# Decoder step on 8 cores: the last stage's programs joined to the chunk stage's block, and its weights and x loaded behind the last factors

## The chip, the cores and the metric

The kernel runs on the 8 cores of one Trainium2 chip, one program with each core's own inputs. A time is the device time, in microseconds, of the slowest core. Each core has a TensorE (matrix products, here in fp32), a VectorE, a ScalarE and a GpSimd, which work side by side and wait for one another through semaphores, and a SyncE, which issues the transfers between HBM and the on-chip memory.

## The reference

One layer of a hybrid decoder for a prompt of 1024 tokens (cut over the cores, 128 own tokens each) and 8 samples of 4 tokens (one per core). What matters here is the end of the layer:

```
o_rw, rw_state_new = rwkv7_group(p_rw, ...)          # recurrent heads
x = x + concatenate([o_rw, o_mla]) @ w_o              # mix
x = x + memory_attn(rmsnorm(x), mem_k, mem_v)         # w_mq, softmax over 256 memories, w_mo
f, conv_new = conv_ffn(rmsnorm(x), conv_prev, ...)    # w_up (1024 x 5632), 3-tap convolution, gate, w_down
y = rmsnorm(x + f)
```

`rwkv7_group` ends with a mean and a variance over each head's outputs, a gain and a bias, a bonus from r, k and v, and a gate `sigmoid(gd) @ g2`. The recurrence itself goes over the tokens in order.

## The kernel before

`program` runs stage after stage. A stage is a `Block`: for each engine one program, written out by hand, in which waits on semaphores set the order. At a block's end every engine branches out, and `K.recycle` (L194) lets GpSimd clear the semaphores of the stage (L196) and puts a barrier of all engines behind it (L198). SyncE takes part in that barrier too, so whatever SyncE still issues or waits for holds all engines there.

**The chunk stage** (`rwkv_chunk_stage`, L1483; block from L1868) computes the recurrence in chunks of 64 tokens, 16 for the prompt and one more (number `G` = `NCH` = 16) for the sample. A chunk needs factors (`dve_factors`: `rc_KR` and `rc_BK`, made from `kk`, `rw_a`, `rw` and exponentials), products of them, six levels of a triangular inverse that pass from TensorE to ScalarE (`act_level`, L1672) and VectorE (`dve_level`, L1743), the solution and the new state `rc_S`. GpSimd makes the first term of each inverse (`pool_first_terms`, L1766) and scales the old state (`pool_old_state`, L1772). The factors of chunk c+1 are made during chunk c, so the last factors (chunk 16) are made at the start of chunk 15; `kk` and `rw_a` are read no more behind them. The block ends with the sample: `pe_sample_outputs` (L1830) makes its outputs, and `dve_sample_ends` adds up the sample state (semaphore `ns_done`) and copies the outputs into `y` (L1865, `new_o_taken`).

In this block SyncE loads three early weights (`W_next.load`, L2067) and the sample's old state (L1885), then waits for the prompt's new state and writes it (L1888), waits for `ns_done` and writes the sample's (L1891), and at last waits until the prompt's state has been written (`k.out["state"]`). The same block's programs begin with those of two earlier stages (`sample_of`, `prep_of`), whose semaphores are `k.sample` and `k.prep` (called `before`).

**The last stage** (`post_stage`, L2073) holds ten weight slots of 512 KB: three early ones, which are filled during the chunks, and seven late ones, which lie where `kk` and `rw_a` lay. It goes through 90 weights in order (8 of w_o, 8 of w_mq, 8 of w_mo, 44 of w_up, 22 of w_down); `W.load` of weight i waits until weight i - 10 has been multiplied. It begins with products of `y` with a matrix of ones per head (L2186, means), of the squares of the attention's outputs (L2190), of `rk` (L2194, bonus), of the centred squares (L2198, variance) and with g2 (L2205, gate). VectorE opens with two memsets and four products `rk` (L2398 to L2402), centres (L2405) and makes `mix` (L2413, L2429). Then follow the products with w_o (L2211): the attended half of six weights first, then the recurrent half, which needs the last `mix`. SyncE's order here: late weight 0, g2, x, late weights 1 to 6, the cached keys and values, and then the reloads.

Of the kernel before, what the change touches and what calls it, by code (L numbers as in the profile page):

```python
# [1482 lines left out]
def rwkv_chunk_stage(k, c, b, kk, W_next, sample_of, prep_of):  # L1483
# [24 lines left out]
    with ExitStack() as ctx:  # L1508
# [359 lines left out]
        with nc.Block() as block:  # L1868
            @block.sync
            def _(sp):  # L1870
# [23 lines left out]
            @block.gpsimd  # L1894
            def _(pool):
                sample_of[1](pool)
                prep_of[1](pool)
                pool.wait_ge(before["made"], all_values)
                pool.memset(St[:, :, :], 0.0).then_inc(S["s_ready"], 4)
                pool.wait_ge(S["masks"], 16)  # L1900
                pool_first_terms(pool, 0, 0)
                pool_first_terms(pool, 0, 1)
                for c_ in range(NCH):
                    if c_ + 1 == G:
                        pool.wait_ge(S["masks1"], 16)
                    pool_first_terms(pool, c_ + 1, 0)
                    pool_old_state(pool, c_)
                    pool_first_terms(pool, c_ + 1, 1)

            @block.tensor  # L1910
            def _(pe):
# [49 lines left out]
                pe_sample_outputs(pe)  # L1961

            @block.scalar
            def _(act):
# [32 lines left out]
                act_samples(act)  # L1997

            @block.vector
            def _(dve):  # L2000
# [48 lines left out]
                dve_sample_ends(dve)  # L2049

# [22 lines left out]
def post_stage(k, W):  # L2073
# [13 lines left out]
    with ExitStack() as ctx:  # L2087
        x = k.sb(ctx, "x", [P, DK, TO])
        h = k.sb(ctx, "h", [P, DK, TO])
        sq_at = k.here()  # L2090
        sq = k.sb(ctx, "sq", [P, DK, TO])
        M = k.sb(ctx, "mix", [P, DK, TO])
        f = k.sb(ctx, "row_factor", [P, TO])
        g2 = k.sb(ctx, "g2", [P, 512])
        hid_at = k.here()
        hid = k.sb(ctx, "hidden", [P, FK, CV])

        yc, vi, rk, bonus = [k.at(hid_at, n, [P, G, TO], words=i * G * TO) for i, n in enumerate(("yc", "vi", "rk", "bonus"))]
        ks, vs = k.sb(ctx, "cached_k", [P, DK, NM]), k.sb(ctx, "cached_v", [P, 2, D])
        q = k.sb(ctx, "mem_q", [P, DK, TO])  # L2100
        qf = k.sb(ctx, "mem_q_few", [P, DK, 2, 32])
        pr = k.sb(ctx, "mem_p", [P, MH, NM])
        pf = k.sb(ctx, "mem_p_few", [P, 2, NM])
        HO = HALO + OWN

        pT = k.at(sq_at, "mem_pT", [P, MH, 2, HO])
        pfT = k.sb(ctx, "mem_pT_sample", [P, 2, P])
        PER_BANK = 512 // HO
        st = k.sb(ctx, "mem_stat", [P, 4, MH + 2])
        NU = 4  # L2110
        u = k.sb(ctx, "conv_u", [P, NU, OWN + 2 * (S0 + 2 - OWN)])
        cv = k.sb(ctx, "conv_c", [P, NU, CV])
        th = k.sb(ctx, "gate_t", [P, 2, CV])
        past = k.sb(ctx, "past", [P, F2K, CONV - 1])
        cap = k.sb(ctx, "conv_state", [P, F2K, 2, CONV - 1])
        out_bank_of = lambda c: B[(6, 7, 0)[c // PER_BANK]]
        out_of = lambda c: out_bank_of(c)[:, c % PER_BANK * HO:(c % PER_BANK + 1) * HO]
        outs = lambda lo, hi: (M[:, lo:hi, 0:HO], out_bank_of(lo)[:, 0:(hi - lo) * HO].rearrange("p (c n) -> p c n", n=HO))
        yo = q
        Y = own(y[:, :, 1:1 + T])  # L2120
        r_, k_, v_ = [own(rw[:, G * i:G * (i + 1), :T]) for i in range(3)]
        gd = own(rw[:, 13, :T])
        pair = lambda ap, e: ap[:, 2 * e:2 * e + 2, :]
        two = lambda bank: bank[:, 0:2 * TO].rearrange("p (q n) -> p q n", q=2)

        out_bank = lambda m: B[(6, 7, 4, 5, 2, 3, 0, 1)[m]][:, 0:TO]
        ones, heads = k.mask("ones"), k.mask("headones")
        few_cols = slice(0, HALO), slice(S0, TO)
        conv_of = lambda t: (t // 2) + FK * (t % 2)
        assert nc.sbuf_base <= SBUF_TOP - 4 * D * EARLY, (nc.sbuf_base, SBUF_TOP - 4 * D * EARLY)  # L2130

        def multiplied(i):

            if i < 3 * DK:
                return S["made"], i + 1
            if i < 3 * DK + UP:
                return S["up_made"], i - 3 * DK + 1
            return S["down_made"], DK * (i - 3 * DK - UP + 1)
        with nc.Block() as block:
            @block.sync  # L2140
            def _(sp):
                for i in range(len(W.early), W.n):
                    W.load(sp, i)
                    if i == len(W.early):
                        sp.dma_start(g2[:, :], io["rw_g2"]).then_inc(S["g2"], 16)
                        sp.dma_start(x[:, :, :], own(io["x"]).rearrange("(k p) t -> p k t", p=P)).then_inc(S["x_in"], 16)
                sp.dma_start(ks[:, :, :], io["memk"].rearrange("(k p) m -> p k m", p=P)).then_inc(S["kc"], 16)

                sp.wait_ge(k.out["sample_states"], 32)
                sp.dma_start(vs[:, :, :], io["memv"].rearrange("(a p) d -> p a d", p=P)).then_inc(S["vc"], 16)  # L2150
                sp.dma_start(past[:, :, :], io["conv0"]).then_inc(S["past_in"], 16)
                for i in range(W.n, N_POST):

                    sp.wait_ge(*multiplied(i - W.n))
                    W.load(sp, i)
                sp.wait_ge(S["cap"], UP)
                sp.dma_start(io["o_conv"], cap[:, :, :, :].rearrange("p m s j -> p m (s j)")).then_inc(k.out["tokens"], 16)
                for m in range(0, DK, 4):
                    sp.wait_ge(S["y_full"], m + 4)
                    sp.dma_start(io["o_y"][m * P:(m + 4) * P].rearrange("(k p) t -> p k t", p=P), yo[:, m:m + 4, :]).then_inc(k.out["tokens"], 16)  # L2160
                sp.wait_ge(k.out["tokens"], 48)

                sp.wait_ge(k.out["memory"], 32)

            @block.tensor
            def _(pe):
                def linear(first, m, src):

                    i = first + m
                    W.wait(pe, i)  # L2170
                    if i >= 4:
                        pe.wait_ge(S["taken"], i - 3)
                    for kk in range(DK):
                        mm = pe.matmul(B[i % 4][:, 0:TO], W.slot(i)[:, kk * P:(kk + 1) * P], src[:, kk, :],  # L2174
                                       start=(kk == 0), stop=(kk == DK - 1))
                    mm.then_inc(S["made"], 1)

                def sums(j):

                    for m in range(DK):  # L2180
                        pe.wait_ge(S["sq"], DK * j + m + 1)
                        mm = pe.matmul(B[4][:, 0:TO], ones, sq[:, m, :], start=(m == 0), stop=(m == DK - 1))  # L2182
                    mm.then_inc(S["sums"], 1)

                for e in range(2):
                    mm = pe.matmul(B[e][:, 0:2 * TO], heads, pair(Y, e), start=True, stop=True)  # L2186
                mm.then_inc(S["mean"], 1)
                pe.wait_ge(S["m_squared"], 1)
                for i in range(G):
                    mm = pe.matmul(B[7][:, 0:TO], ones, vi[:, i, :], start=(i == 0), stop=(i == G - 1))  # L2190
                mm.then_inc(S["m_sum"], 1)
                pe.wait_ge(S["rk"], G)
                for e in range(2):
                    mm = pe.matmul(B[4 + e][:, 0:2 * TO], heads, pair(rk, e), start=True, stop=True)  # L2194
                mm.then_inc(S["bonus"], 1)
                pe.wait_ge(S["squared"], 1)
                for e in range(2):
                    mm = pe.matmul(B[2 + e][:, 0:2 * TO], heads, pair(sq, e), start=True, stop=True)  # L2198
                mm.then_inc(S["var"], 1)
                pe.wait_ge(S["g2"], 16)  # L2200
                pe.wait_ge(S["gated"], 1)
# [15 lines left out]
                for m in range(DK - 2):  # L2217
                    mixed_down(m, attended)
# [172 lines left out]
            def _(dve):  # L2391
# [102 lines left out]
                for i in range(FK):  # L2494
                    convolve(2 * i)
                    if i:
                        hidden(i - 1)
# [160 lines left out]
```

## Time and profile before

| | us |
|---|---|
| median of 3 runs (798.03 to 799.43) | 798.24 |
| profiled execution | 797.36 |
| its span on the slowest core (7) | 795.3 |
| spans of all cores | 784.1 to 795.3 |
| chunk stage's last work ends, last stage's first product starts (core 7) | 576.50, 579.27 |
| TensorE busy, share of the span | 94% |
| VectorE, ScalarE, GpSimd busy | 52%, 36%, 9% |

The profile is that of the slowest core. Times count from the start of its span. TensorE is busy nearly everywhere, but "busy" says neither at which clock it runs nor whether the work is on the path that sets the end; for that the chain of waits and the granted clock of a stretch are read. In the rows, PE is TensorE, DVE VectorE, ACT ScalarE, POOL GpSimd and SPq the queue in which SyncE issues transfers. An fp32 product of the last stage shows as two records.

### The profile page before, as it was taken

Reading aid. Unit: us, or ns where it says so; the run is one execution under the profiler, and the core shown is the slowest. Engines: PE = TensorE matmul, PEld = TensorE weight load, DVE = VectorE, ACT = ScalarE, POOL = GpSimd, SP = SyncE. Lnnn points to the kernel's source line nnn. Section 1 sums busy time; section 2 is a strip of 40 time slices with the busy share of each in tenths; the row PEclk is TensorE's granted clock in tenths of the full one; section 3 lists DMA queues with packets and bytes.
Section 4 is the critical chain, followed back from the end, with each engine's and each line's share of the span. In section 5 each row is a group of like instructions: output and inputs, shape, how many; then the busy total and the mean of one; then the engine's idle time right before and its main releaser. Section 6 shows DMA issues by size and latency. Waiting matters only on the chain. (4 is left out here: it accounts for less than half of the span.)

```text
span 795.3 us, 22671 instructions; the slowest of 8 cores (784.1 to 795.3 us)
## 1 busy us (share of the span) xinstructions
PE 746.1 (94%) x9696; PEld 685.7 (86%) x9696; DVE 412.4 (52%) x1115; ACT 290.0 (36%) x689; POOL 68.4 (9%) x99
## 2 busy tenths in 40 slices
PE   5999999999998978998999999999889899999995
PEld 4999999984654648987999999999879699999995
DVE  4696668451444148587545555565462314666302
ACT  5822121104354164224455445544132225444201
POOL 0014220000032000000111111110000000000000
PEclk9999999999799598999999999999989899999998
DMA  8523322306021223433200000000079637888861
GB/s 241 182 65 115 100 71 88 107 2 158 5 62 41 69 74 115 126 125 122 89 5 3 5 4 5 3 5 5 10 222 327 216 110 261 275 281 285 271 219 29
DMA packets 35146, 89.41 MB, mean 112 GB/s; under 512 B 5940, under 2 KB 15956, under 8 KB 34856
## 3 DMA queue, kind: packets, MB, share of 16 engines
q1 hardware_dynamic: 33384, 83.50, 33.2%
q0 software_dynamic: 1664, 4.46, 2.0%
q8 instruction: 78, 1.28, 0.7%
q14 instruction: 20, 0.16, 0.1%
HBM read 84.75 MB, written 3.20 MB: 111 GB/s over the span
## 5 line engine op out<-in xcount | busy, mean ns | idle before, releaser
L352 PE MATMUL psum<-h_high,pj_part 128*128 128x344 f32 (+1 forms) x704 | 164.4, 318 | 9.7 <-DVE pj_part L497 8.7
L352 PEld LDWEIGHTS psum<-h_high,pj_part 128*128 128x128 f32 x704 | 121.1, 191 | 11.2 <-issue 8.6
L352 PE MATMUL psum<-h_low,pj_part 128*128 128x344 f32 (+1 forms) x352 | 111.0, 315 | 0.0
L1590 PE MATMUL psum<-rc_W 64*64 64x64 f32 x1296 | 99.7, 219 | 2.2 <-issue 2.2
L1672 ACT ACTIVATE rc_W<-psum 128x256 f32<-128x256 f32 (+1 forms) x162 | 58.6, 362 | 98.0 <-PE psum L1590 97.0
L1590 PEld LDWEIGHTS psum<-rc_W 64*64 64x64 f32 x1296 | 87.4, 134 | 3.3 <-issue 3.3
L1581 PE MATMUL psum<-rc_W 64*64 64x128 f32 (+1 forms) x768 | 71.0, 266 | 0.2 <-DVE rc_W L1743 0.2
L352 PEld LDWEIGHTS psum<-h_low,pj_part 128*128 128x128 f32 x352 | 67.0, 190 | 0.6
L2289 PE MATMUL psum<-h,weights_late 128*128 128x138 f32 x512 | 61.2, 280 | 0.0
L2289 PEld LDWEIGHTS psum<-h,weights_late 128*128 128x128 f32 x512 | 60.7, 189 | 0.0
L402 ACT ACTIVATE pj_part<-pj_slot 128x1024 fp32r<-128x1024 f32 x19 | 20.1, 1059 | 82.4 <-PE psum L352 82.2
L1581 PEld LDWEIGHTS psum<-rc_W 64*64 64x64 f32 x768 | 48.2, 135 | 0.5 <-issue 0.3
L1538 PE MATMUL psum<-rc_KR,rc_BK 64*64 64x128 f32 x544 | 45.8, 276 | 2.7 <-DVE rc_BK L1708 2.7
L1743 DVE TENSOR_TENSOR rc_W<-rc_W,psum 128x128 f32<-128x128 f32 x64 | 18.4, 288 | 51.2 <-ACT rc_W L1672 51.2
L1538 PEld LDWEIGHTS psum<-rc_KR,rc_BK 64*64 64x64 f32 x544 | 32.8, 138 | 3.2 <-issue 3.1
L235 PE MATMUL psum<-mk_high,mk_part 128*128 128x256 f32 x128 | 27.2, 305 | 5.6 <-DVE mk_part L1380 3.4
L530 DVE TENSOR_TENSOR rw<-psum,acc 128x344 f32<-128x344 f32 (+1 forms) x29 | 13.5, 475 | 35.3 <-PE psum L352 35.3
L1587 PE MATMUL psum<-rc_TT,rc_W 64*64 64x32 f32 (+1 forms) x512 | 31.4, 212 | 0.0
L2296 PE MATMUL psum<-hidden,weights_late 128*128 128x136 f32 x256 | 30.2, 279 | 0.4 <-DVE conv_u L2470 0.4
L2296 PEld LDWEIGHTS psum<-hidden,weights_late 128*128 128x128 f32 x256 | 29.9, 190 | 0.6 <-DVE conv_u L2470 0.6
L1766 POOL TENSOR_TENSOR rc_W<-rc_masks,rc_W 128x128 f32<-128x128 f32 x34 | 15.5, 455 | 166.3 <-DVE rc_W L1715 166.3
L491 DVE TENSOR_TENSOR pj_part<-pj_slot,pj_part 128x1024 fp32r<-128x1024 f32 x19 | 23.2, 1222 | 9.3 <-ACT pj_part L402 9.1
(396 smaller groups left out, 1596.0 us busy)
## 6 DMA issues: line engine op xcount, KB each, us to landing
weights_late<-in_w_post SPq DMA_DIRECT2D x63, 512.0 KB, 5.3
weights_early<-in_w_post SPq DMA_DIRECT2D x27, 512.0 KB, 5.5
pj_slot<-in_w_in SPq DMA_DIRECT2D x19, 512.0 KB, 4.2
mk_slot<-in_w_mkv SPq DMA_DIRECT2D x16, 512.0 KB, 4.0
rw<-in_x SPq DMA_DIRECT2D x4, 688.0 KB, 13.5
mp_uq<-in_w_uq SPq DMA_DIRECT2D x1, 1536.0 KB, 11.5
rw<-in_x SPq DMA_DIRECT2D x4, 344.0 KB, 7.6
rot<-in_rot SPq DMA_DIRECT2D x1, 1032.0 KB
```

What stands on the lines that cost most here:

```text
L235: mm = pe.matmul(ps, w(a, kk), rhs(b, kk), start=(kk == 0 and n == 0), stop=(kk == nk - 1 and n == 2))
L352: mm = pe.matmul(ps, part[:, j, a, kk * P:(kk + 1) * P], third((H, L)[b][:, kk, :], n)[:, cols], start=(kk == 0 and i == 0), stop=(kk == D ...
L402: act.activation(part[:, m % 2, 0], slot[:, m % 2], ACT.Copy).then_inc(S["w_high"], 1)
L491: dve.tensor_tensor(part[:, m % 2, 1], slot[:, m % 2], part[:, m % 2, 0].bitcast(F32), ALU.subtract)\
L1538: pe.matmul(PX[hf][h, at(256 * q + 128 * j, P)], BK[h, p, j, :], planes(KR, h, p, KR0), start=True, stop=True)
L1581: mm = pe.matmul(out(NT_, h, P, lo), W[h, p, N_, :], planes(W, h, p, NT_)[:, lo:], start=True, stop=True)
L1587: mm = pe.matmul(out(TT_, h, CH, lo), W[h, p, N_, :], (TT[h, p, lo:] if lo else W[h, p, TT_, :]), start=True, stop=True)
L1590: mm = pe.matmul(out(N_, h), W[h, p, NT_, :], W[h, p, N_, :], start=True, stop=True)
L1672: act.activation(W_[c_ % 2][:, of(hf), moved, :], level_ps(hf)[:, :, moved, :], ACT.Copy).then_inc(S["n_taken"], 1)
L1743: dve.tensor_tensor(out, TT[:, of(hf), lo:] if lev > 3 else W[:, of(hf), TT_, :], level_ps(hf)[:, :, TT_, lo:], ALU.add)\
L2289: mm = pe.matmul(B[t % 8][:, 0:TO], W.slot(i)[:, kk * P:(kk + 1) * P], h[:, kk, :], start=(kk == 0), stop=(kk == DK - 1))
L2296: mm = pe.matmul(B[m][:, 0:CV], W.slot(3 * DK + UP + j)[:, m * P:(m + 1) * P], hid[:, j, :], start=(j == 0), stop=(j == FK - 1))
```

## The change

1. The last stage has no block of its own. `post_stage` becomes a function that places its tiles at fixed addresses behind the late weights and gives back five functions; the chunk stage calls them at the end of its own SyncE, TensorE, ScalarE and VectorE programs. The `recycle` between the stages is gone.
2. In the place of that barrier stand waits: TensorE's first product waits for `new_o_taken`; ScalarE's squares of the attention's outputs wait for `new_o`; the load of g2 waits for `new_o`, that of the cached keys for `ns_done`.
3. The loads of the seven late weights and of x stand in `early_sync`, behind a wait for the last factors, ahead of the writing of the states. g2 is loaded behind the writing of the sample's state.
4. Since no `recycle` frees semaphores in time, GpSimd clears those of the two earlier stages in chunk 1, behind a wait for the sample's old state, and the last stage takes them.

The diff, cut to its core (the bodies of the moved programs are otherwise the same):

```diff
-def rwkv_chunk_stage(k, c, b, kk, W_next, sample_of, prep_of):
+def rwkv_chunk_stage(k, c, b, kk, W_next, sample_of, prep_of, make_post):
...
                     pool_first_terms(pool, c_ + 1, 1)
+                    if c_ == 1:
+                        pool.wait_ge(S["sb_in"], 32)
+                        nc.clear_and_free_semaphores(list(k.sample.values()) + list(before.values()))
+
+            post_of = make_post()
...
                     sp.dma_start(SB[h, :, :], by_half(io["s0"])[j]).then_inc(S["sb_in"], 16)
+                post_of[0](sp)
                 sp.wait_ge(S["s_ready"], 4 * (NCH + 1))
...
                     sp.dma_start(by_half(io["o_rwkv_s"])[j], SB[h, :, :]).then_inc(k.out["sample_states"], 16)
+                post_of[1](sp)
                 sp.wait_ge(k.out["state"], 32)
...
                 pe_sample_outputs(pe)
+                post_of[-3](pe)
...
                 act_samples(act)
+                post_of[-2](act)
...
                 dve_sample_ends(dve)
+                post_of[-1](dve)
...
-def post_stage(k, W):
+def post_stage(k, W, base):
...
+    R, at = k.rc, [base]
+
+    def place(name, shape):
+        size = 4
+        for n in shape[1:]:
+            size *= n
+        tile = k.at(at[0], name, shape)
+        at[0] += (size + 31) // 32 * 32
+        return tile
...
+    def early_sync(sp):
+
+        sp.wait_ge(R["factors"], factor_count(NCH))
+        for i in range(len(W.early), W.n):
+            W.load(sp, i)
+            if i == len(W.early):
+                sp.dma_start(x[:, :, :], own(io["x"]).rearrange("(k p) t -> p k t", p=P)).then_inc(S["x_in"], 16)
+
+    def sync(sp):
+        sp.wait_ge(R["new_o"], 1)
+        sp.dma_start(g2[:, :], io["rw_g2"]).then_inc(S["g2"], 16)
+        sp.wait_ge(R["ns_done"], 1)
+        sp.dma_start(ks[:, :, :], io["memk"].rearrange("(k p) m -> p k m", p=P)).then_inc(S["kc"], 16)
...
+        pe.wait_ge(R["new_o_taken"], 2)
+        for e in range(2):
+            mm = pe.matmul(B[e][:, 0:2 * TO], heads, pair(Y, e), start=True, stop=True)
...
+        act.activation(gd, gd, ACT.Tanh, scale=0.5).then_inc(S["sig"], 1)
+        act.wait_ge(R["new_o"], 1)
+        act.activation(vi[:, :, :], k.mla[:, :, :], ACT.Square).then_inc(S["m_squared"], 1)
...
-            rwkv_chunk_stage(k, k.y, a, kk, W, sample, prep)
-        k.recycle()
-        with ExitStack() as pctx:
-            k.sb(pctx, "weights_area", [P, LATE * D])
-            post_stage(k, W)
+            rwkv_chunk_stage(k, k.y, a, kk, W, sample, prep, lambda: post_stage(k, W, post_at + 4 * LATE * D))
```

What stands in a row on TensorE where the stages meet. Before, from the sample's last outputs (L1830) on:

```order
2792 L1826 MATMUL psum<-rc_AO,rc_SAnew 64x64 x2
2793 L1828 MATMUL psum<-rc_AO,rc_tv 64x64 x2
2794 L1830 MATMUL psum<-rc_KR,rc_SB 64x4 x2
2795 L1868 UNCONDITIONAL_BRANCH
2796 L2165 UNCONDITIONAL_BRANCH [waits barrier_Pool_Activation_PE_DVE_SP_release]
2797 L2186 MATMUL psum<-y,masks 128x276 x2
2798 L2190 MATMUL psum<-vi,masks 128x138 [waits pj_x_sums]
```

Now, in the same place (semaphores carry the name of the stage that had them first; `pj_x_sums` is the one for the squares of the attention's outputs):

```order
2792 L1826 MATMUL psum<-rc_AO,rc_SAnew 64x64 x2
2793 L1828 MATMUL psum<-rc_AO,rc_tv 64x64 x2
2794 L1830 MATMUL psum<-rc_KR,rc_SB 64x4 x2
2795 L2210 MATMUL psum<-y,masks 128x276 [waits rc_new_o_taken]
2796 L2210 MATMUL psum<-y,masks 128x276
2797 L2214 MATMUL psum<-vi,masks 128x138 [waits pj_x_sums]
2798 L2214 MATMUL psum<-vi,masks 128x138 x3
```

The two branches and the wait for the barrier's release are gone, and the first product of the last stage carries the wait for the copies into `y`.

SyncE's transfers from the sample's old state (`rc_SB` loaded) on, before:

```order
46 L1885 DMA rc_SB<-in_s 64x4x64
47 L1888 DMA o_rwkv_p<-rc_S 64x4x64 [waits rc_s_ready]
48 L1888 DMA o_rwkv_p<-rc_S 64x4x64
49 L1891 DMA o_rwkv_s<-rc_SB 64x4x64 [waits rc_ns_done]
50 L1891 DMA o_rwkv_s<-rc_SB 64x4x64
51 L1868 UNCONDITIONAL_BRANCH [waits state_out]
52 L2140 UNCONDITIONAL_BRANCH [waits barrier_Pool_Activation_PE_DVE_SP_release]
53 L2067 DMA weights_late_2638<-in_w_post 128x1024
54 L2145 DMA g<-in_rw_g 128x512
55 L2146 DMA x<-in_x 128x8x138
56 L2067 DMA weights_late_2639<-in_w_post 128x1024
```

Now, with five more late weights where the line of dots is:

```order
46 L1908 DMA rc_SB<-in_s 64x4x64
47 L2079 DMA weights_late_2638<-in_w_post 128x1024 [waits rc_factors]
48 L2165 DMA x<-in_x 128x8x138
49 L2079 DMA weights_late_2639<-in_w_post 128x1024
...
55 L1912 DMA o_rwkv_p<-rc_S 64x4x64 [waits rc_s_ready]
56 L1912 DMA o_rwkv_p<-rc_S 64x4x64
57 L1915 DMA o_rwkv_s<-rc_SB 64x4x64 [waits rc_ns_done]
58 L1915 DMA o_rwkv_s<-rc_SB 64x4x64
59 L2169 DMA g_2787<-in_rw_g 128x512 [waits rc_new_o]
60 L2171 DMA cached_k<-in_memk 128x8x256 [waits rc_ns_done]
```

The late weights and x have moved ahead of both states' output, and g2 stands alone behind it.

GpSimd in chunk 1 (L1766 is the first term, L1772 the old state), as a piece of the difference:

```order
 L1772 TENSOR_TENSOR rc_S<-rc_S,rc_end 128x256 [waits rc_end,rc_s_ready]
-L1766 TENSOR_TENSOR rc_W<-rc_masks,rc_W 128x2x64 [waits rc_l_taken] x2
+L1766 TENSOR_TENSOR rc_W<-rc_masks,rc_W 128x2x64 [waits rc_l_taken]
+L1888 ISA [waits rc_sb_in]
+L1888 ISA x2
+L1766 TENSOR_TENSOR rc_W<-rc_masks,rc_W 128x2x64 [waits rc_l_taken]
```

Three clearing instructions (L1888 of the changed kernel) stand between the second first term of chunk 2 and the first one of chunk 3.

## Rows read from the trace of the kernel before

**Rows 1.** Spans of the cores: core, span, mean granted TensorE clock.

```profile
core 7: 795.3 us, clock 0.958
```

**Rows 2.** Chain that ended last, core 7, last stage: start us, us, what.

```profile
579.27 2.19 PE psum L2186 x4
...
581.49 0.81 DVE yc L2405 x2
...
593.63 0.45 DVE mix L2429
...
660.84 83.04 PE psum L2289 x704
```

**Rows 3.** Timeline, core 7: start us, us, engine, line, what [idle before].

```profile
573.61 1.30 SPq L1888 DMA_DIRECT2D o_rwkv_p<-rc_S  x2
...
575.02 0.26 PE L1830 MATMUL psum<-rc_KR,rc_SB 64*64 64x4 f32 x4
...
576.25 0.25 DVE L1865 COPY y<-psum 128x16 f32<-128x16 f32 x2
576.36 1.24 SPq L1891 DMA_DIRECT2D o_rwkv_s<-rc_SB  x2
579.22 0.35 SPq L2067 DMA_DIRECT2D weights_late<-in_w_post  x1
...
579.27 2.18 PE L2186 MATMUL psum<-y,masks 128*128 128x276 f32 x4 [3.99 <-PEq L198]
...
579.85 1.15 DVE L2402 SCALAR_TENSOR_TENSOR rk<-rw,vecs 128x138 f32<-128x138 f32 x4
```

**Rows 4.** DMA issues, 570 to 600: KB each, median us to landing.

```profile
o_rwkv_p<-rc_S SPq DMA_DIRECT2D x2, 64.0 KB, 2.9
```

**Rows 5.** Timeline, core 7, at the boundary ahead of the sample stage.

```profile
271.18 0.34 DVE L935 TENSOR_TENSOR mla<-psum,mp_wide 64x8 f32<-64x8 f32 x2 [7.95 <-ACT mp_wide L875]
...
272.45 1.07 PE L1043 MATMUL psum<-rw,qabs_s 128*32 128x512 f32 x3 [1.60 <-PEq L198]
```

**Rows 6.** Stretches, core 7: busy PE, PEld, DVE, ACT, POOL; clock, DMA share, GB/s.

```profile
577.00:578.00 1.00, 0.00 (x0) 0.00 (x0) 0.00 (x0) 0.00 (x0) 0.00 (x0) 0.84 0.25 64
...
584.00:585.00 1.00, 1.00 (x5) 0.79 (x4) 0.30 (x1) 0.66 (x2) 0.00 (x0) 0.74 0.86 184
...
642.00:643.00 1.00, 1.00 (x7) 1.00 (x8) 0.00 (x0) 0.00 (x0) 0.00 (x0) 0.77 0.00 0
...
645.00:646.00 1.00, 1.00 (x6) 1.00 (x6) 0.30 (x1) 0.22 (x1) 0.00 (x0) 0.52 0.00 0
```

**Rows 7.** Timeline of VectorE, core 7: the last factor.

```profile
551.33 0.42 DVE L1708 TENSOR_TENSOR rc_BK<-rw,rc_exp 128x256 f32<-128x256 f32 x1
```

**Rows 8.** Timeline of TensorE, core 7, last stage.

```profile
584.73 1.09 PE L2198 MATMUL psum<-sq,masks 128*128 128x276 f32 x4
...
587.75 3.07 PE L2211 MATMUL psum<-mix,weights_early 128*128 128x138 f32 x24 [0.98 <-DVE bonus L2417]
...
594.12 3.10 PE L2211 MATMUL psum<-mix,weights_early 128*128 128x138 f32 x24 [0.27 <-DVE mix L2429]
...
609.33 5.82 PE L2174 MATMUL psum<-h,weights_early 128*128 128x138 f32 x48
...
651.24 5.82 PE L2174 MATMUL psum<-mix,weights_early 128*128 128x138 f32 x48
```

**Rows 9.** Stretches, core 7, columns as in rows 6.

```profile
600.00:620.00 20.00, 20.00 (x172) 20.00 (x171) 4.03 (x11) 2.33 (x8) 0.00 (x0) 1.00 1.00 323
640.00:700.00 60.00, 59.72 (x493) 59.63 (x493) 27.45 (x106) 24.99 (x69) 0.00 (x0) 0.97 0.72 234
```

**Rows 10.** The page's DMA issues: KB each, median us to landing.

```profile
weights_late<-in_w_post SPq DMA_DIRECT2D x63, 512.0 KB, 5.3
```

**Rows 11.** Timeline of GpSimd, core 7, between chunks 1 and 2.

```profile
405.45 0.46 POOL L1766 TENSOR_TENSOR rc_W<-rc_masks,rc_W 128x128 f32<-128x128 f32 x1 [9.25 <-DVE rc_W L1715]
```

**Rows 12.** Timeline of SyncE's queue, core 7: the sample's old state.

```profile
375.30 2.53 SPq L1885 DMA_DIRECT2D rc_SB<-in_s  x2
```

**Rows 13.** DMA issues, 370 to 400: KB each, median us to landing.

```profile
rc_SB<-in_s SPq DMA_DIRECT2D x2, 64.0 KB, 8.3
```

More of the change, by code:

```diff
@@ L1868, in rwkv_chunk_stage, with _ @@
         with nc.Block() as block:
+            @block.gpsimd
+            def _(pool):
+                sample_of[1](pool)
+                prep_of[1](pool)
+                pool.wait_ge(before["made"], all_values)
+                pool.memset(St[:, :, :], 0.0).then_inc(S["s_ready"], 4)
+                pool.wait_ge(S["masks"], 16)
+                pool_first_terms(pool, 0, 0)
+                pool_first_terms(pool, 0, 1)
+                for c_ in range(NCH):
+                    if c_ + 1 == G:
+                        pool.wait_ge(S["masks1"], 16)
+                    pool_first_terms(pool, c_ + 1, 0)
+                    pool_old_state(pool, c_)
+                    pool_first_terms(pool, c_ + 1, 1)
+                    if c_ == 1:
+                        pool.wait_ge(S["sb_in"], 32)
+                        nc.clear_and_free_semaphores(list(k.sample.values()) + list(before.values()))
+            post_of = make_post()
             @block.sync
@@ new lines, in post_stage @@
+    R, at = k.rc, [base]
[6 more added lines that the diff above has]
+        return tile
+    x = place("x", [P, DK, TO])
+    h = place("h", [P, DK, TO])
+    sq_at = at[0]
+    sq = place("sq", [P, DK, TO])
+    M = place("mix", [P, DK, TO])
+    f = place("row_factor", [P, TO])
+    g2 = place("g2", [P, 512])
+    hid_at = at[0]
+    hid = place("hidden", [P, FK, CV])
@@ new lines, in post_stage @@
+    yc, vi, rk, bonus = [k.at(hid_at, n, [P, G, TO], words=i * G * TO) for i, n in enumerate(("yc", "vi", "rk", "bonus"))]
+    ks, vs = place("cached_k", [P, DK, NM]), place("cached_v", [P, 2, D])
+    q = place("mem_q", [P, DK, TO])
+    qf = place("mem_q_few", [P, DK, 2, 32])
+    pr = place("mem_p", [P, MH, NM])
+    pf = place("mem_p_few", [P, 2, NM])
+    HO = HALO + OWN
+    pT = k.at(sq_at, "mem_pT", [P, MH, 2, HO])
+    pfT = place("mem_pT_sample", [P, 2, P])
+    PER_BANK = 512 // HO
@@ new lines, in post_stage @@
+    yo = q
+    Y = own(y[:, :, 1:1 + T])
+    r_, k_, v_ = [own(rw[:, G * i:G * (i + 1), :T]) for i in range(3)]
+    gd = own(rw[:, 13, :T])
+    pair = lambda ap, e: ap[:, 2 * e:2 * e + 2, :]
+    two = lambda bank: bank[:, 0:2 * TO].rearrange("p (q n) -> p q n", q=2)
+    out_bank = lambda m: B[(6, 7, 4, 5, 2, 3, 0, 1)[m]][:, 0:TO]
+    ones, heads = k.mask("ones"), k.mask("headones")
+    few_cols = slice(0, HALO), slice(S0, TO)
+    conv_of = lambda t: (t // 2) + FK * (t % 2)
+    assert at[0] <= SBUF_TOP - 4 * D * EARLY, (at[0], SBUF_TOP - 4 * D * EARLY)
@@ new lines, in scalar, with squares, root, first_tap @@
+    def scalar(act):
+        def squares(j, m, gain=None):
+            if gain:
+                act.activation(h[:, m, :], x[:, m, :], ACT.Copy, scale=k.vec(gain, m)).then_inc(S["scaled"], 1)
+            act.activation(sq[:, m, :], x[:, m, :], ACT.Square).then_inc(S["sq"], 1)
+        def root(j):
+            act.wait_ge(S["sums"], j + 1)
+            act.activation(f[:, :], (B[4] if j < 2 else B[0])[:, 0:TO], ACT.Sqrt, bias=k.mask("eps", 1), scale=1.0 / D)\
+               .then_inc(S["f_root"], 1)
+        act.activation(gd, gd, ACT.Tanh, scale=0.5).then_inc(S["sig"], 1)
+        act.wait_ge(R["new_o"], 1)
+        act.activation(vi[:, :, :], k.mla[:, :, :], ACT.Square).then_inc(S["m_squared"], 1)
+        act.wait_ge(S["centred"], 2)
+        act.activation(sq[:, 0:G, :], yc[:, :, :], ACT.Square).then_inc(S["squared"], 1)
+        act.wait_ge(S["m_sum"], 1)
+        act.activation(f[:, :], B[7][:, 0:TO], ACT.Sqrt, bias=k.mask("eps", 1), scale=1.0 / 512).then_inc(S["m_root"], 1)
+        act.wait_ge(S["var"], 1)
+        for e in range(2):
+            act.activation(pair(vi, e), two(B[2 + e]), ACT.Sqrt, bias=k.mask("lnx_eps", 1), scale=1.0 / HD).then_inc(S["root"], 1)
+        for i in range(G):
+            act.wait_ge(S["normed"], i // 2 + 1)
+            act.activation(yc[:, i, :], yc[:, i, :], ACT.Identity, bias=k.vec("rw_lnx_b", i), scale=k.vec("rw_lnx_g", i))\
+               .then_inc(S["gained"], 1)
+        for m in range(DK):
+            act.wait_ge(S["taken"], m + 1)
+            squares(0, m, "g_mem_q")
+        root(0)
+        act.wait_ge(S["few0"], 1)
+        act.wait_ge(S["taken"], 2 * DK)
+        for s in range(2):
+            act.activation(qf[:, :, s, 0:few_cols[s].stop - few_cols[s].start], q[:, :, few_cols[s]], ACT.Copy).then_inc(S["few"], 1)
+        act.wait_ge(S["m_ready"], 1)
+        for a in range(MH):
+            act.activation(pr[:, a, :], B[a // 2][:, a % 2 * NM:(a % 2 + 1) * NM], ACT.Exp, bias=st[:, 1, a:a + 1], scale=MSCALE,
+                           accum_out=st[:, 2, a:a + 1]).then_inc(S["e_done"], 1)
+        act.wait_ge(S["m_ready"], 2)
+        for s in range(2):
+            act.activation(pf[:, s, :], B[2][:, s * NM:(s + 1) * NM], ACT.Exp, bias=st[:, 1, MH + s:MH + s + 1], scale=MSCALE,
+                           accum_out=st[:, 2, MH + s:MH + s + 1]).then_inc(S["e_done"], 1)
+        act.wait_ge(S["t_made"], 1)
+        act.activation(pT[:, 0:2, :, HALO:], B[3].rearrange("p (h a n) -> p h a n", h=2, a=2), ACT.Copy).then_inc(S["t0"], 1)
+        act.wait_ge(S["t_made"], 3)
+        for mt in range(2):
+            act.activation(pT[:, :, mt, 0:HALO], B[5][:, mt * P:(mt + 1) * P].rearrange("p (h n) -> p h n", h=MH)[:, :, 0:HALO], ACT.Copy)\
+               .then_inc(S["t2"], 1)
+        act.activation(pfT[:, :, :].rearrange("p a n -> p (a n)"), B[5][:, 2 * P:4 * P], ACT.Copy).then_inc(S["t3"], 1)
+        for bank in (0, 2):
+            act.wait_ge(S["o_made"], bank + 1)
+            to, made = outs(bank * PER_BANK, min((bank + 1) * PER_BANK, DK))
+            act.activation(to, made, ACT.Copy).then_inc(S["ao"], 1)
+        for m in range(DK):
+            act.wait_ge(S["taken"], 2 * DK + m + 1)
+            squares(1, m, "g_ffn")
+        root(1)
+        act.wait_ge(S["past_in"], 16)
+        def first_tap(t):
+            act.wait_ge(S["up_taken"], t + 1)
+            act.activation(u[:, t % NU, S0 - 2:S0], past[:, conv_of(t), :], ACT.Copy).then_inc(S["past"], 1)
+            act.wait_ge(S["past"], t + 1)
+            if t >= NU:
+                act.wait_ge(S["hid"], (t - NU) // 2 + 1)
+            act.activation(cv[:, t % NU, :], u[:, t % NU, 2:U], ACT.Identity, bias=k.vec("conv_b", conv_of(t)),
+                           scale=k.vec("conv_w", 2 * F2K + conv_of(t))).then_inc(S["c_first"], 1)
+        def gate(i):
+            act.wait_ge(S["c_done"], 2 * i + 1)
+            if i >= 2:
+                act.wait_ge(S["hid"], i - 1)
+            act.activation(th[:, i % 2, :], cv[:, 2 * i % NU, :], ACT.Tanh, scale=0.5).then_inc(S["tanh"], 1)
+        for i in range(FK):
+            first_tap(2 * i)
+            first_tap(2 * i + 1)
+            gate(i)
+        for m in range(DK):
+            act.wait_ge(S["added"], m + 1)
+            squares(2, m)
+        root(2)
@@ L2512 @@
+    return early_sync, sync, tensor, scalar, vector
 EARLY, LATE = 3, 7
```

655 lines of the change are left out of this document (260 added, 395 removed).

## Prediction

> **What bounds the kernel now.** I read the spans first: core 7 is the slowest and its 795.3 us are the ones profiled [rows 1]. That execution took 797.36 us, so 2.06 us lie outside the span, and the median of the runs shown is 798.24 us, 0.88 us more. I make the sum against the profiled execution and then move it to the median.
>
> Then I read the chain of waits behind the chunks. From the first product of the last stage (579.27) to the end it is one unbroken chain of work: TensorE, VectorE and ScalarE hand over to each other with 0.02 to 0.05 us between them, and no transfer stands in it [rows 2]. So whatever moves the head of that chain forward by some time moves the end by the same time, unless a link grows or another releaser comes last.
>
> The third view is the timeline across the boundary [rows 3]. TensorE's last product of the chunk block starts at 575.02 and ends at 575.28. VectorE's last copy of the sample's outputs ends at 576.50. The next product starts at 579.27. Between 576.50 and 579.27 no compute engine works. What holds them: SyncE issues the two output transfers of the sample state from 576.36 to 577.60, and it waits for the prompt state, whose second issue ends at 574.91 and whose landing takes 2.9 us from an issue that starts at about 574.3, so until about 577.2 [rows 3, 4]. Only then does it join the barrier; clearing and the release take from 577.60 to 579.22, 1.6 us. At an earlier boundary of the same kind, where SyncE had nothing pending, VectorE ended at 271.52 and TensorE started at 272.45, 0.9 us [rows 5]. So 2.77 us of pure stop are here, 1.1 of them SyncE's and 1.6 barrier.
>
> **The change, part by part.**
>
> The barrier goes. TensorE's first product now waits for the two copies into y alone. They end at 576.50 and a handover costs 0.05, so it starts at 576.55 in place of 579.27: 2.72 us earlier. ScalarE's and VectorE's programs also run on. ScalarE has no more chunk work by then, so its tanh and its squares are no releaser.
>
> The first product itself. It took 2.18 us [rows 3] because the granted clock stood at its lower level, 1.2 GHz: the row of 577 to 578 falls to 0.84 and that of 584 to 585 climbs back from it (0.74), so the fall comes about 577.7 and the rise about 584.5 [rows 6]. Ahead of the fall TensorE had stood still since 575.28. Four products' records of the same shape took 1.09 us with the clock at 2.4 GHz [rows 8]. The stop shrinks from 4.0 us to 1.3 us, so I expect the first product mostly at the full rate, done at 577.6. Then VectorE is what comes last: its opening steps ended at 581.00, 1.73 us behind TensorE's start [rows 3], hence now at about 578.3. The centring (581.49 [rows 2]) starts at 578.3 to 578.8: a gain of 2.7 (product at the half rate) to 3.2 us (full rate). Behind it the links are the same instructions: squares, table load, root, reciprocals, the mix that ended at 594.08 [rows 2].
>
> What is late next. Ahead of the weight products TensorE waits for VectorE: 0.98 us idle at 587.75 for the bonus, and 0.27 us at 594.12 for the mix [rows 8]. So the attended half of the first weights (twice the 24 records of 3.07 us) has only 0.27 us of room before it is itself the link. That is the second step of the forecast, and the rivals turn on it.
>
> The loads of the seven late weights and x move from 579.22 to behind the last factors. VectorE's last factor is the row at 551.33, done at 551.75 [rows 7]. Seven times 512 KB and 552 KB are 4.24 MB; at the 323 GB/s of a saturated stretch [rows 9] that is 13.1 us, from 551.75 to 565. SyncE's eight issues are over before the prompt state's (573.61 [rows 3]), so nothing is queued behind them that is due. They gain nothing on core 7, since no product waited for a weight there; what they do is take the transfers out of the stretch in which the chain, now earlier, would meet them. They cost nothing if the chunk's instructions don't slow down beside transfers. The nearest rows: 48 records of the same product took 5.82 us with the transfer engines at 1.00 and 5.82 us with them at 0.72 [rows 8, 9]. I take zero and keep 0 to 4.4 us (the rival below) as the bound.
>
> g2 now comes behind the sample's outputs. SyncE is free of these at 577.60, so g2 is issued at 577.65. A transfer of twice its size lands 5.3 us after its issue [rows 10], a small one in 2.9 [rows 4], so g2 is there at 580.5 to 583. Its user follows the products that ended at 585.82 [rows 8], 6.55 us behind the first one; that is 583.1 now, less the 1 us or more that a full clock saves. So it is due at about 582, and TensorE would be idle behind it until about 584.5 anyway. Cost zero, at most 0.3. The cached keys and values follow and are due only in the attention, two rounds of eight weights later.
>
> GpSimd clears the two stages' semaphores in the second chunk. Three instructions are queued ahead of its next first term. It ended its last one at 396.20 and sat 9.25 us idle until 405.45 [rows 11]. The wait for the sample state that is added is over by then: issued until 377.83, landing 8.3 us later, 386 [rows 12, 13]. The 1.6 us of the barrier hold one such clear and bound it from above; three at that price are 4.8 us, so 4 us of cover are left even then. Without that cover each microsecond would delay TensorE's level 1, which reads the first term. Cost zero.
>
> Sum on the profiled execution: 797.36 minus 2.7 to 3.2, so 794.2 to 794.7; moved to the median, 795.0 to 795.5.
>
> **The rivals.**
>
> *The half-rate stretch moves into the dense products.* Today the low clock lies over work that the chain hardly needs. If the opening products run at the full rate, TensorE is through them at about 581.8 and then idles until about 584.5 (an estimate from the records' times in rows 3 and 8), 2.7 us instead of 0.98. The clock may fall there and stay down over the attended products. Low stretches in the trace are 3.4 us (642.5 to 646.0) or 6.8 us (577.7 to 584.5) long [rows 6]. The first costs half of 3.4, 1.7, minus the 0.27 of room: 1.4 us. The second costs 3.4 minus 0.27: 3.1 us. The gain is then 3.2 minus 1.4, 1.8 us (median 796.4), or 3.2 minus 3.1, 0.1 us (798.1). For it: both low stretches follow an idle or thinly used TensorE, and 2.7 us is near the 4.0 that brought the fall. Against it: the wait of 0.98 brought none.
> The Trainium skill ("TensorE: Matmul & The Clock Gate", section "HAM oscillation — how this bites in real kernels") says that TensorE's waits between bursts bring the gate down, so that the next burst starts slow; by that rule the later, denser burst pays here. The trace agrees on the fall behind the 4.0 us stop and leaves open what 2.7 us bring.
>
> *Slower: the transfers stretch the last chunk.* 13.1 us of saturated transfers now lie over the chunk's chain, which hands over again and again between three engines. If all of it ran a third slower, 4.4 us would be lost, 1.4 more than the 3.0 gained: 799.7. It decides from 3.0 / 13.1, 23% on. Against it stand the equal 5.82 us.
>
> *The stop does not close.* If SyncE or a semaphore still held TensorE, the gain would be 0 to 1 us. The rows of the changed program show TensorE's next product behind its last one with the wait for the copies alone, so I give it nothing of its own.
>
> *More than planned.* Later low stretches, such as that at 642.5, fall elsewhere by chance; on a core where it fits, the gain reaches 4 us (794.2).
>
> **How the numbers follow.** The forecast (gain 2.7 to 3.2): 0.50. Low stretch of 3.4 us displaced: 0.27. Of 6.8 us: 0.12. Slower: 0.05. More: 0.06. The likeliest time is 798.24 minus 2.9, 795.3 us. Range 794.0 to 797.8: it takes in the forecast, the short displaced stretch, the better case and the better half of the long one. A difference under 0.2% (1.6 us) can't be told from none here. Faster by more, under 796.64: 0.50, plus 0.06, plus about 0.16 of the displaced 0.27, which lies around 796.4: 0.72. Slower 0.05, within 0.2%: 0.23.
>
> **What would show each step.** In the changed profile: the first product of the last stage within 0.1 us of VectorE's copies, and 1.1 us long rather than 2.2; the centring 1.8 to 2.3 us behind the copies in place of 5.0; no idle time of TensorE put down to a transfer or a semaphore of g2; seven weight loads from about 552 on and GpSimd's first terms as far apart as before; and the attended products' 24 records in 3.1 us each time. If those take 4 us and more, the clock rival holds. The prediction is wrong if the chunk periods have grown near 552 to 565, or if the time from the centring to the end isn't the 213.8 us (581.49 to 795.3) of before within some 1.5 us.

## The result and the profile after

The changed kernel is slower. Its ratio to the kernel before is 1.0053 (95% interval 1.0038 to 1.0067), and the medians are 800.95 and 798.03 us. (Ratios and stretches here compare undisturbed runs and cores only, ten and eight of the eleven runs of each in this case; medians are over all.) The forecast was 0.4% faster. The profiled execution took 800.25 us, its slowest core is 0:

```profile
core 0: 798.3 us, clock 0.962
```

The boundary did what was foretold. The timeline of core 0, against [rows 3] and [rows 2]:

```profile
579.68 1.32 SPq L1912 DMA_DIRECT2D o_rwkv_p<-rc_S  x2
...
582.32 0.25 DVE L1865 COPY y<-psum 128x16 f32<-128x16 f32 x2
582.43 1.25 SPq L1915 DMA_DIRECT2D o_rwkv_s<-rc_SB  x2
...
582.62 1.20 PE L2210 MATMUL psum<-y,masks 128*128 128x276 f32 x4 [1.27 <-DVE y L1865]
...
584.13 0.78 DVE L2428 SCALAR_TENSOR_TENSOR yc<-psum,y 128x276 f32<-128x276 f32 x2
...
587.84 1.21 PE L2229 MATMUL psum<-rw,g 128*128 128x138 f32 x8 [0.98 <-DMA g<-in_rw_g]
```

The first product starts 0.05 us behind VectorE's copies (582.57), runs 1.20 us, and the centring starts 1.56 us behind the copies in place of 4.99. But the copies themselves are late: 582.57 here, 576.50 on the slowest core before. What lies ahead of them is the last chunk, and the chain that ended last names the place (start us, us, what):

```profile
558.62 3.71 issue
...
567.88 1.03 issue
...
596.25 0.45 DVE mix L2452
596.75 9.71 PE psum L2235 x80
```

Before, the chain reached from the end back to the last stage's first product and held no such pieces [rows 2]; it stopped there, at the barrier, so for the last chunk TensorE's waits are compared instead. "issue" is time in which the engine waited for nothing that the profile shows. TensorE's waits from 545 to 584 on core 0 (line waited at, releaser: us in total, times, longest):

```profile
PE psum L1538 <- issue: 3.7, 1, 3.7
PE psum L2210 <- DVE y L1865: 1.3, 1, 1.3
PE psum L1555 <- issue: 1.0, 1, 1.0
PE psum L1789 <- ACT rc_tm L1677: 0.9, 1, 0.9
PE psum L1590 <- issue: 0.6, 1, 0.6
```

And all of them on core 7 before, from 545 to 577:

```profile
PE psum L1789 <- ACT rc_tm L1677: 0.9, 1, 0.9
PE psum L1555 <- issue: 0.4, 1, 0.4
```

It stands where the loads now run. SyncE issues them from 549.24:

```profile
549.24 0.35 SPq L2079 DMA_DIRECT2D weights_late<-in_w_post  x1
549.63 0.43 SPq L2165 DMA_DIRECT2D x<-in_x  x1
550.10 4.97 SPq L2079 DMA_DIRECT2D weights_late<-in_w_post  x6
```

GpSimd's first terms show the same stand from the other side; the distance of the last two was 2.06 us on every core before (on core 7 559.28 and 561.34) and is 5.97 here:

```profile
545.21 0.46 POOL L1766 TENSOR_TENSOR rc_W<-rc_masks,rc_W 128x128 f32<-128x128 f32 x1 [0.91 <-DVE rc_W L1715]
557.73 0.46 POOL L1766 TENSOR_TENSOR rc_W<-rc_masks,rc_W 128x128 f32<-128x128 f32 x1 [12.07 <-DVE rc_W L1715]
...
563.70 0.46 POOL L1766 TENSOR_TENSOR rc_W<-rc_masks,rc_W 128x128 f32<-128x128 f32 x1 [4.82 <-DVE rc_W L1715]
```

One table separates the stretches. I measured, on each of the eight cores, from the end of the last factor to VectorE's copies, from there to the centring, and from there to the end (mean, least and most, us):

| kernel | last factor to copies | copies to centring | centring to end |
|---|---|---|---|
| before | 23.9 (23.1 to 24.8) | 5.0 | 213.9 (212.5 to 215.9) |
| changed | 30.7 (29.3 to 33.4) | 1.6 | 213.4 (212.5 to 214.2) |

The change takes 3.4 us out of the boundary and puts 6.8 us into the last chunk. The sum, +3.4, stands against +4.2 us by the ratio (0.53% of 798); the slowest core and the starts of the last factor vary by more than the 0.8 us between the two.

### The profile page after: what moved, and what is told of

It is laid out like the page before. It is cut to its first block, busy times and chain, and to the rows that moved or that the text cites. A ratio compares the mean times of both kernels' runs of the same rounds, so it can differ in the third digit from the quotient of the medians.

```text
span 798.3 us, 22652 instructions; the slowest of 8 cores (791.5 to 798.3 us)
## 1 busy us (share of the span) xinstructions
PE 744.1 (93%) x9696; PEld 684.3 (86%) x9696; DVE 412.5 (52%) x1115; ACT 290.0 (36%) x689; POOL 68.7 (9%) x99
## 4 chain that ended last, share of the span: by engine, by line
PE 57%; DVE 4%; ACT 2%; issue 2%; ACTq 0%; DVEq 0%
PE psum L2313 10%; PE psum L1581 5%; PE psum L2320 5%; PE psum L1590 5%; PE psum L2197 4%; PE psum L1538 4%; PE psum L235 3%; PE psum L1300 2%; PE psum L1587 2%; PE psum L2235 1%; PE psum L1552 1%; PE psum L1253 1%; PE psum L1584 1%; PE psum L1604 1%; PE psum L1615 1%
## 5 line engine op out<-in xcount | busy, mean ns | idle before, releaser
L352 PE MATMUL psum<-h_high,pj_part 128*128 128x344 f32 (+1 forms) x704 | 164.2, 318 | 10.2 <-DVE pj_part L497 9.0
L530 DVE TENSOR_TENSOR rw<-psum,acc 128x344 f32<-128x344 f32 (+1 forms) x29 | 13.5, 474 | 35.4 <-PE psum L352 35.4
L1766 POOL TENSOR_TENSOR rc_W<-rc_masks,rc_W 128x128 f32<-128x128 f32 x34 | 15.5, 456 | 172.1 <-DVE rc_W L1715 172.1
```

The lines of the kernel that those rows point to most:

```text
L352: mm = pe.matmul(ps, part[:, j, a, kk * P:(kk + 1) * P], third((H, L)[b][:, kk, :], n)[:, cols], start=(kk == 0 and i == 0), stop=(kk == D ...
```

## The experiments

The theories. **Supply:** TensorE's instructions come over the same transfer engines; a saturated burst delays them, and TensorE stands in the chunk, where it goes through them fastest. **Memory:** writes into on-chip memory slow the engines. **Join:** the joined program or GpSimd's clearing costs the time, and the burst only lies beside it.

**1. The join without the burst.**

```diff
     def early_sync(sp):
-        sp.wait_ge(R["factors"], factor_count(NCH))
-        for i in range(len(W.early), W.n):
-            W.load(sp, i)
...
+        pass
...
         sp.dma_start(g2[:, :], io["rw_g2"]).then_inc(S["g2"], 16)
+        for i in range(len(W.early), W.n):
+            W.load(sp, i)
+            if i == len(W.early):
+                sp.dma_start(x[:, :, :], own(io["x"]).rearrange("(k p) t -> p k t", p=P)).then_inc(S["x_in"], 16)
```

> The changed kernel with one part undone: the loads of the seven late weights and x stand behind g2 at the end of the chunk stage's work again, everything else stays joined. If the saturated transfers in the last chunks hold up TensorE (in the profile of the changed kernel it stood 3.7 us for nothing but its own issue at 562.33), the stretch from the last factor to VectorE's copies goes back from 33 us to about 25 us, the gain at the boundary (centring 1.6 us behind the copies in place of 5.0) stays, and the time is 3 to 3.5 us below before: 795. If the joined program or GpSimd's clearing cause the loss, it stays at 801.

Measured: ratio 0.9962 (0.9943 to 0.9981), 3.0 us faster than before. Last factor to copies 23.8 us (23.4 to 24.4), copies to centring 1.6. GpSimd's clearing and the joined program are in this kernel, so **join** falls.

**2. The burst without the join.** The kernel before, with the late weights loaded behind the last factors.

```diff
+                sp.wait_ge(S["factors"], factor_count(NCH))
+                for i in range(len(W_next.early), W_next.n):
+                    W_next.load(sp, i)
                 sp.wait_ge(S["s_ready"], 4 * (NCH + 1))
```

> The kernel before with one part of the change alone: the seven late weights are loaded behind the last factors, the two blocks and the barrier stay. If the transfers are the cause, the last chunk grows by 5 to 7 us and the time is 803 to 805. If the join is the cause, it stays at 798.

Measured: ratio 1.0062 (1.0040 to 1.0085), so +5.0 us. On cores 0 to 3, last factor to copies is 28.7 us (27.3 to 29.7). Both stops are there on core 1, the one by the barrier too:

```profile
PE psum L1538 <- issue: 4.3, 1, 4.3
PE psum L2186 <- PEq L198: 4.0, 1, 4.0
```

The burst costs 5.0 us without the join and, from 0.9962 to 1.0053, 7.3 us with it (x and its 552 KB are in the burst there too, 4.24 MB in place of 3.67). The join gains 3.0 us without the burst and 0.7 us beside it; the intervals of the four ratios are 0.2% wide to each side, so I read no interaction into this.

**3. Less of it, and less at a time.** Three of the seven weights behind the last factors; and, in the second kernel (its edit is shown), four, each issued when the one before has landed. The rest and x come behind g2 in both.

```diff
-        for i in range(len(W.early), W.n):
+        for i in range(len(W.early), len(W.early) + 4):
+            if i > len(W.early):
+                W.wait(sp, i - 1)
             W.load(sp, i)
```

> The changed kernel with three of the seven late weights behind the last factors, the other four and x at the end. If TensorE's loss follows the length of the saturated stretch (1.57 MB, 5 us in place of 13 us), it is 1.5 to 3 us in place of 6, and the time is 796.5 to 798. If a single transfer in that place is enough to upset the chunk, it is 801.

> Four late weights behind the last factors, each issued only when the one before has landed, so that a single transfer is pending at a time; the other three and x at the end. If the loss comes from what is queued ahead of TensorE's own instruction loads, a shallow queue costs little: under 1.5 us of standing in the last chunk, time 795 to 796.5. If the mere presence of writes into on-chip memory slows the engines, four weights cost more than the three of the half-burst kernel: 797.5 to 799.

Measured: ratios 0.9983 (0.9963 to 1.0003) and 0.9989 (0.9973 to 1.0004); last factor to copies 25.7 us (24.2 to 27.9) and 26.2 us (24.9 to 27.8), so 1.9 and 2.4 us above the join alone. For the half burst the forecast held. The paced kernel's waits for issue were 1.7 us a core in this stretch (0.4 in the join alone, 1.5 in the half burst), but its time came out above the 795 to 796.5 that I expected: the paced weights cost about 0.6 us each, as the three at once did. Core 0 of each, half and paced:

```profile
PE psum L1590 <- issue: 2.5, 2, 1.4
```

```profile
PE psum L1555 <- issue: 2.1, 1, 2.1
```

By the rule that I had written down, four paced weights costing more than three at once would speak for **memory**. The difference, 0.5 us between means that spread over 3 us, doesn't carry that, and per weight there is none; the next two runs ask it directly.

**4. A burst that never touches on-chip memory.** Seven transfers of 512 KB from the weights' array to a scratch array in HBM, which nobody reads; behind the last factors, and in the second kernel behind those of chunk 6.

```diff
     def early_sync(sp):
-        pass
+        sp.wait_ge(R["factors"], factor_count(NCH))
+        for i in range(7):
+            sp.dma_start(io["scratch"][i][:, 0:D], io["w_post"][20 + i]).then_inc(k.copied, 16)
```

> j_late (joined, late weights and x at the end) with a burst of seven transfers of 512 KB behind the last factors that read the weights' array and write a scratch array in HBM, so that no transfer touches on-chip memory and nobody waits for them. If the burst holds up TensorE's own instruction loads in the transfer engines, TensorE again stands for its issue in the last chunk, 2 to 5 us per core, and the time is 4 to 6 us above j_late's 796.9 against a before of 799.2 (ratio to before 1.001 to 1.004). If writes into on-chip memory slow the engines there, nothing is lost: ratio 0.996.

> The same burst from HBM to HBM, but behind the factors of chunk 6, in the middle of the recurrence. If the cause is TensorE's instruction supply in any chunk, the period of the chunks beside the burst grows by 2 to 5 us in all, as at the end. If the end of the stage is special (its longer chunks with outputs, new code behind them), the middle loses under 1 us.

Measured: ratios 1.0173 (1.0144 to 1.0201) and 1.0149 (1.0090 to 1.0207), 17 and 15 us above the join alone, from three and four runs: the direction of **supply** and three times the size that I had written. Last factor to copies is 35.4 us at the end (29.8 to 38.6), 11.6 more than in the join alone; the profiled execution was the shortest of that kernel, 807.94 us beside 811.05 and 812.41. TensorE's waits on core 7, first of the kernel with the burst at the end:

```profile
PE psum L1538 <- issue: 5.6, 1, 5.6
PE psum L1555 <- issue: 4.2, 1, 4.2
```

and of the one with the burst in the middle, 430 to 470:

```profile
PE psum L1606 <- issue: 6.4, 1, 6.4
PE psum L1581 <- issue: 3.9, 1, 3.9
```

There the step from one chunk's second first term to the next chunk's first one grew from 9.1 us to 23.1 us and was back at once. GpSimd in the kernel with the burst, then in the join alone:

```profile
442.01 0.46 POOL L1766 TENSOR_TENSOR rc_W<-rc_masks,rc_W 128x128 f32<-128x128 f32 x1 [0.91 <-DVE rc_W L1715]
465.14 0.46 POOL L1766 TENSOR_TENSOR rc_W<-rc_masks,rc_W 128x128 f32<-128x128 f32 x1 [22.67 <-DVE rc_W L1715]
...
476.39 0.46 POOL L1766 TENSOR_TENSOR rc_W<-rc_masks,rc_W 128x128 f32<-128x128 f32 x1 [8.68 <-DVE rc_W L1715]
```

```profile
438.76 0.46 POOL L1766 TENSOR_TENSOR rc_W<-rc_masks,rc_W 128x128 f32<-128x128 f32 x1 [0.91 <-DVE rc_W L1715]
447.89 0.46 POOL L1766 TENSOR_TENSOR rc_W<-rc_masks,rc_W 128x128 f32<-128x128 f32 x1 [8.67 <-DVE rc_W L1715]
```

No byte of this burst goes into on-chip memory, so **memory** isn't needed for the loss; the end of the stage isn't special either. The single instructions keep their length (0.46 us above, 0.28 us for VectorE's step at L1715 before, in the changed kernel and beside this burst). The queues show what is thinned out. From 430 to 470 on core 7, the kernel with the burst and the join alone (queue, kind: packets, MB, share):

```profile
q1 hardware_dynamic: 1008, 3.67, 48.3%
q8 instruction: 6, 0.10, 1.0%
```

```profile
q8 instruction: 9, 0.15, 1.5%
```

And from 552 to 566, the changed kernel on core 0, then the kernel before on core 7:

```profile
q1 hardware_dynamic: 2009, 4.13, 99.0%
q8 instruction: 1, 0.02, 0.4%
```

```profile
q8 instruction: 3, 0.05, 1.3%
```

Each of these packets of q8 carries 16 KB of instructions. The counts alone don't tell cause from effect, since an engine that stands also uses up fewer instructions. The order in time does. On core 0 of the changed kernel, the packet records of the trace have one that starts at 551.7 and the next only at 559.7, which lands at 560.7. TensorE had run dry at 558.62, ahead of the next packet's start, and went on 1.6 us behind its landing:

```profile
562.33 0.65 PE L1538 MATMUL psum<-rc_KR,rc_BK 64*64 64x128 f32 x8 [3.71 <-issue]
```

It is so everywhere. In the changed kernel TensorE stood fourteen times for over 1 us for issue around the last chunk, on all eight cores, and each time it went on 1.2 to 1.8 us behind the landing of a packet of q8. From 368 to 590, in the eleven profiled executions of this case, there are 81 such stands, and each ends 1.0 to 1.8 us behind such a landing, though the packets start over 3 us apart. So q8 brings TensorE's instructions, and what it waited for was the next packet.

**5. A version that is faster than both.** First the three early weights one by one behind chunks 1, 3 and 5; then also g2 and four late weights as soon as the sample's outputs are made, ahead of the writing of the sample's state, and x behind them.

```diff
+                for i in range(len(W_next.early)):
+                    sp.wait_ge(S["s_ready"], 4 * (2 * i + 3))
+                    W_next.load(sp, i)
                 post_of[0](sp)
```

> j_late with the three early weights no longer loaded in one burst at chunk 0 but one each behind chunks 1, 3 and 5. In the kernel before, TensorE stood up to 1.1 us for its issue beside that burst on some cores. If instruction supply is what counts, a single 512 KB transfer costs 0 to 0.5 us each, so up to 0.5 us may be won: ratio to before 0.995 to 0.997, as j_late within its interval.

> j_spread with g2 and four late weights issued as soon as the sample's outputs are made, ahead of the writing of the sample's state, and x behind them. In j_late's profile TensorE waits up to 1.6 us for g2 and up to 2.3 us for late weights on four of eight cores. If these waits are on the path, the time falls by up to 1 to 2 us below j_spread's: ratio to before 0.993 to 0.995. If VectorE's chain hides them, it stays at 0.9956.

> The same kernel as j_spread, beside j_best on the same chip, as its comparison: ratio to before 0.994 to 0.997.

Measured: 0.9956 (0.9938 to 0.9973) and, on another chip, 0.9955 (0.9938 to 0.9971) for the spread loads; 0.9933 (0.9909 to 0.9958) for the last version, median 793.49 beside 797.23. Against the join alone (0.9962) the spreading is not told apart. The waits for transfers at the boundary are gone in the last version. Core 3 of the join alone, then core 1 of the last one, from 565 to 605:

```profile
PE psum L2235 <- DMA weights_late<-in_w_post: 2.3, 2, 1.9
PE psum L2229 <- DMA g<-in_rw_g: 1.6, 1, 1.6
```

```profile
PE psum L2238 <- DVE bonus L2443: 1.9, 1, 1.9
```

Its profile still has the same 213.6 us from the centring to the end as that of the spread loads. So VectorE's chain hides most of these waits, as the second half of my expectation said, and whether the last version gains 0.2% over the spread one stays open: the intervals overlap.

## Why the prediction was wrong

**The boundary: right, and 0.2 us too small.** The first product started 0.05 us behind the copies, as put. It took 1.20 us, close to the 1.1 expected at the full rate. The gain up to the centring was 3.4 us, 0.2 above the upper end of 2.7 to 3.2, since the centring came 1.56 us behind the copies and not 1.8 to 2.3. The join alone gives that as time: 3.0 us.

**The low clock moves into the dense products: did not happen.** I gave it 0.39. The attended products, against [rows 8], ran at the full rate, and the next wait for the mix is 0.48 us:

```profile
590.37 3.07 PE L2235 MATMUL psum<-mix,weights_early 128*128 128x138 f32 x24 [1.32 <-DVE mix L2436]
...
596.75 3.10 PE L2235 MATMUL psum<-mix,weights_early 128*128 128x138 f32 x24 [0.48 <-DVE mix L2452]
```

The stretch from the centring to the end is 213.4 us against 213.9. More low clock did come, but in the last chunk (below).

**The moved loads: this step failed.** I wrote that they "cost nothing if the chunk's instructions don't slow down beside transfers", took zero, and bounded it by 0 to 4.4 us. It measured 6.8 us. The condition was the wrong one: the instructions did not slow down, they arrived late. And the rows that I rested on, the equal 5.82 us at shares of 1.00 and 0.72 [rows 8, 9], could not show it, for two reasons. The 0.72 is the mean of 60 us. At the second row itself, from 651 to 657, the share was 0.80, and at the first, from 609 to 615, it was 0.98, so two busy stretches were compared and none that was quiet. And they come from a stage in which TensorE goes through 172 records in 20 us, 8.6 per microsecond; in the chunks there are 28 in a microsecond on average (1131 from 430 to 470) and up to 42. By q8 it is six packets in 100 us (600 to 700) against nine in 40. A stage that consumes its instructions a quarter to a third as fast is no evidence that a chunk is never short of them. The nearer row was in the trace: TensorE's waits beside the burst of the three early weights, where it stood up to 1.1 us for its issue in chunk 0 of the kernel before. The sign of being wrong that the prediction had named, chunk periods grown near 552 to 565, came.

**Its rival: right in its place, 0.05 in weight, and too small.** "The transfers stretch the last chunk" had the place and the sign. The price of 4.4 us was that of a third more on every instruction.

The waits put down to issue hold 4.6 us a core (3.0 to 5.5), against 0.4 before, so 4.2 of the 6.8 us. The other 2.6 us fit the lower clock that follows TensorE's stand; the rows of three stretches of core 0 (columns as in [rows 6]), two of them with the transfer engines nearly idle:

```profile
564.00:565.00 1.00, 1.00 (x25) 1.00 (x23) 0.68 (x3) 0.00 (x0) 0.16 (x1) 0.50 1.01 414
571.00:572.00 1.00, 1.00 (x26) 1.00 (x23) 0.12 (x1) 0.00 (x0) 0.00 (x0) 0.50 0.00 0
575.00:576.00 1.00, 1.00 (x24) 1.00 (x23) 0.00 (x0) 0.45 (x2) 0.00 (x0) 0.50 0.07 16
```

TensorE had stood still from 558.6 to 562.3 ahead of them. Between the last factor and the copies the clock stood at its lower level, 1.2 GHz, for 6.8 us a core (3.4 to 10.2); before, it did so for 3.4 us on core 7 and nowhere else, 0.4 us a core. At half the rate the 6.4 us more cost at most 3.2 us (an estimate from these rows). Experiment 2 has the comparison without it: on its cores 0 and 3 the clock stayed at the full rate, and the stretch was 27.3 and 28.0 us, 3.4 and 4.1 above the mean of before, with 3.2 and 3.1 us more of waits for issue; on core 1, with 6.8 us at the lower level, it was 29.7 us, 5.8 above, with 3.9 us more of waits. How much of the 2.6 us the clock alone makes up was not measured by a run of its own.

**g2: right in cost, wrong in its sign.** The prediction wanted no idle time of TensorE for it, and TensorE waited 0.9 to 1.5 us for it on four cores. VectorE's chain came last there all the same: on core 0 the gate's products ended at 589.05, while VectorE was busy with its reciprocal and its mix until 589.57. **GpSimd's clearing: right.** It costs nothing that the join alone shows.

## What to carry to other kernels

Before moving loads into a stage with "free" transfer engines, ask how fast that stage consumes instructions: 3.67 and 4.24 MB under a chunk of many small products cost 5 and 7 us, and under the large products of the last stage TensorE has no wait for issue in the trace. Look in the waits for "issue" beside every burst that is there already, and choose the row to compare with by the rate of instructions, not by the shape of the product. Here the loads need not have moved at all: taking out the barrier alone gave the 3 us.

## What the runs showed of the hardware

TensorE's instructions come in packets of 16 KB on a queue (q8) that shares the transfer engines: nine in 40 us of quiet chunks, six beside a burst in which TensorE stood for 10.3 us. It goes on 1.0 to 1.8 us behind the landing of a packet that was late. A burst from HBM to HBM of 3.67 MB (15 and 17 us lost) does more harm than 3.67 MB into on-chip memory (5 us, in the kernel with the barrier); it also lasted longer, 21.3 us from its first packet to its last on core 7 against 13.0 us on core 1 of experiment 2. Loading one transfer at a time didn't protect the supply: four single ones cost 2.4 us. Which part of the way is short, the engines' queues or the reads of HBM, the runs don't separate.

The Trainium skill ("Runtime: NRT & Kernel Launch", section "Instruction fetch mechanics") says that each engine's sequencer refills its instructions in 16 KiB blocks over a transfer queue of its own while it runs, at a cost that is mostly hidden. The block size agrees with q8's packets here. That the cost is hidden holds for the quiet last chunk of the kernel before (waits for issue of 0.4 us a core) and not beside a burst (4.6 us). The same skill ("SBUF — State Buffer", section "Who interferes with whom") says that a transfer never contends with a compute engine for on-chip memory; nothing here speaks against it, since GpSimd's and VectorE's instructions keep their 0.46 and 0.28 us beside the bursts, and the burst that stays in HBM does the harm as well. The runs show that the memory isn't the only way in which a transfer can hold up an engine.
